# Delta rule: SyncE's order of block loads, and the products with the state as quadrants

**Trace summary.** The page is one execution under the profiler, slowest core; times in us unless marked ns, Lnnn a source line. Parts: engine busy times, 40 slices in busy tenths (PEclk is TensorE's granted clock), DMA queues, the critical chain, the costliest instruction groups (busy, mean ns, idle before and its releaser), DMA issues. The chain is left out here.

```text
span 1696.2 us, 30104 instructions
## 1 busy us (share of the span) xinstructions
PE 1526.3 (90%) x11835; PEld 1338.9 (79%) x11835; DVE 999.6 (59%) x1696; ACT 616.2 (36%) x1101; POOL 674.2 (40%) x809
## 2 busy tenths in 40 slices
PE   5899989999689877667899789999999999999995
PEld 2678889999567656556677689999999999788874
DVE  1661019630466644323434798887777776879895
ACT  2531133331344442112324444343333333544352
POOL 0531023221000036431214449999999997000011
PEclk8999999999799987556699899999999999999998
DMA  8536533230321158333233212222222222976872
GB/s 335 180 123 204 161 96 91 78 92 16 130 81 36 32 169 210 78 89 95 101 115 100 79 45 77 77 77 77 77 77 77 77 77 79 335 261 200 277 242 87
DMA packets 140671, 208.24 MB, mean 123 GB/s; under 512 B 48248, under 2 KB 82344, under 8 KB 137330
## 3 DMA queue, kind: packets, MB, share of 16 engines
q1 hardware_dynamic: 133362, 196.28, 35.8%
q10 hardware_dynamic: 7168, 10.03, 1.7%
HBM read 163.23 MB, written 42.91 MB: 122 GB/s over the span
## 5 line engine op out<-in xcount | busy, mean ns | idle before, releaser
L2999 DVE SCALAR_TENSOR_TENSOR kept<-kept 128x1024 f32<-128x1024 f32 x84 | 149.2, 1776 | 60.8 <-ACT kept L2915 59.3
L3318 POOL TENSOR_SCALAR fd_ss<-fd_ss 128x1 f32<-128x1 f32 (+1 forms) x9 | 4.7, 528 | 234.7 <-ACT fd_junk L3440 234.7
L826 PE MATMUL fp_ps<-h_hi,fp_whi 128*128 128x364 f32 (+1 forms) x384 | 87.4, 336 | 8.5 <-ACT fp_whi L894 8.5
L502 PE MATMUL tp_psZ<-tp_wA,h_hi 128*128 128x512 f32 (+3 forms) x288 | 85.8, 380 | 3.5 <-POOL h_lo L419 2.4
L826 PE MATMUL fp_ps<-h_lo,fp_whi 128*128 128x364 f32 (+1 forms) x384 | 86.1, 333 | 0.0
L2357 PE MATMUL lane<-op_w,h_hi 128*128 128x512 f32 (+1 forms) x252 | 80.0, 399 | 0.0
L826 PEld LDWEIGHTS fp_ps<-h_hi,fp_whi 128*128 128x128 f32 x384 | 67.9, 193 | 9.2 <-ACT fp_whi L894 9.2
L868 POOL TENSOR_TENSOR fp_wlo<-fp_w,fp_whi 128x1024 fp32r<-128x1024 f32 x15 | 38.4, 2561 | 82.3 <-ACT fp_whi L894 82.3
L2861 ACT ACTIVATE fu_whi<-fu_s 128x512 fp32r<-128x512 f32 x40 | 25.3, 632 | 125.8 <-PE lane L2710 83.4
L2710 PE MATMUL lane<-fu_thi,w_hi 128*128 128x272 f32 x320 | 67.1, 291 | 4.3 <-POOL w_lo L2756 4.3
L1189 PE MATMUL fa_psT<-fa_dg,fa_p 128*128 128x128 f32 x432 | 58.6, 287 | 12.9 <-ACT fa_pt L1106 12.9
(11 more groups left out here) (491 smaller groups left out, 4620.0 us busy)
## 6 DMA issues: line engine op xcount, KB each, us to landing
wa<-in_w_ada SPq DMA_DIRECT2D x24, 1024.0 KB, 5.7
w_raw<-in_w_up SPq DMA_DIRECT2D x88, 256.0 KB, 2.7
fd_b<-in_w_down SPq DMA_DIRECT2D x86, 256.0 KB, 3.6
fd_a<-scr_y SPq DMA_DIRECT2D x86, 256.0 KB, 3.8
scr_y<-kept SPq DMA_DIRECT2D x21, 544.0 KB, 4.3
fp_w<-in_w_fm SPq DMA_DIRECT2D x15, 512.0 KB, 3.6
scr_qkv<-fp_y SPq DMA_DIRECT2D x9, 512.0 KB, 3.2
dr_stg<-scr_qkv SPq DMA_DIRECT2D x8, 576.0 KB, 5.8
```

What stands on the lines that cost most here:

```text
L502: last = pe.matmul(psZ[k % 2][0:ROWS[t], 0:n], h[:, kk, cols(t)], w[:, x, kk, :], start=(kk == 0 and m == 0), stop=(kk == KD - 1 and m == 2))
L826: pe.matmul(ps[k][:, n, 0:w], w_hi[:, k, kk, :], h[:, kk, c:c + w], start=(kk == 0 and h is K.h_hi), stop=False)
L2999: one = dve.scalar_tensor_tensor(yp, a, w, yp, ALU.mult, ALU.add)
L3318: pool.tensor_scalar(ss[0:rows, k, 1:2], ss[0:rows, k, 0:1], 1.0 / D, EPS, ALU.mult, ALU.add).then_inc(r_chain, 1)
```

**Starting point.**

| what | value |
|---|---|
| time, median of 3 runs | 1698.13 us (1696.7 to 1703.1) |
| profiled execution | 1697.93 us, span 1696.2 us |
| PE busy over the span | 1526.3 us (90%) |
| 725.7 to 753.3 us of the span: PE busy, granted clock | 14.21 of 27.60 us, 0.50 |
| 770.7 to 786.6 us: PE busy, granted clock | 9.71 of 15.90 us, 0.71 |
| 803 to 819 us: PE busy, granted clock | 15.17 of 16.00 us, 0.50 |

**Task.**

```python
lower = jnp.where(strict, jnp.einsum('bhncd,bhnsd->bhncs', kb, k) * decay, 0.0)
sol = lax.linalg.triangular_solve(lower + jnp.eye(C), rhs, left_side=True, lower=True)
u, w = sol[..., :dv], sol[..., dv:]
def step(S, xs):                       # one chunk after the other
    v_new = u_c - jnp.einsum('bhck,bhkv->bhcv', w_c, S)
    o = jnp.einsum('bhck,bhkv->bhcv', q_c, S) + jnp.einsum('bhcs,bhsv->bhcv', a_c, v_new)
    S = S * gl[..., None, None] + jnp.einsum('bhck,bhcv->bhkv', k_c, v_new)
    return S, o
```

**Change tried.**

`levels` becomes two functions, `first_level` (the four `lt` loads) and `upper_levels` (`l1`, `l2`). In SyncE's loop the `lt` loads of a tile are issued two rounds earlier than its `l1` and `l2` loads, and `again`, `gates`, `solved` and `spread` change places around them. Apart from that, each product of the state with 64 rows by 128 columns of weights becomes two with 64 by 64, so 48 matmuls of an iteration stand in place of 24; the results are the same.

```diff
--- before.py
+++ after.py
@@ -1514,7 +1514,7 @@
                     sp.dma_start(K.scr_T[w].rearrange("i q x -> (i q) x")[o:o + rows], (bt[0:rows, g], btT[0:rows, g % 2])[w].rearrange("p r c -> p (r c)"))\
                         .then_inc(t_out[g], 16)
 
-            def levels(i):
+            def first_level(i):
 
                 k, src = i % 2, K.la_at(i, P, 1)
                 sp.wait_ge(la_out[i % 3], 32 * (i // 3 + 1))
@@ -1524,6 +1524,11 @@
                 for b in range(4):
                     s, t = slice(32 * b, 32 * b + 16), slice(32 * b + 16, 32 * b + 32)
                     sp.dma_start(lt[s, k, :, 16:32], src[s, :, t]).then_inc(lt_in[k], 16)
+
+            def upper_levels(i):
+
+                k, src = i % 2, K.la_at(i, P, 1)
+                sp.wait_ge(la_out[i % 3], 32 * (i // 3 + 1))
                 after(sp, x2_mm, i - 2)
                 for s, t in ((0, 1), (2, 3)):
                     sp.dma_start(l1[row32[s], k], src[row32[s], :, row32[t]]).then_inc(l12_in[k], 16)
@@ -1565,30 +1570,41 @@
                     solved((i - 4) // 2)
                 if i == 5:
                     spread(sp, 0)
-                    levels(1)
+                    first_level(1)
+                    upper_levels(1)
                 if i == 7:
-                    levels(2)
+                    first_level(2)
+                    upper_levels(2)
                 if i >= 6:
                     again(i - 6)
             spread(sp, 2)
+            first_level(3)
             gates(0)
             gates(1)
-            for i in range(3, NP):
-                levels(i)
-                again(i)
-                gates(i - 1)
-                if i == 5:
+            first_level(4)
+            for j in range(NP - 1):
+                if j == 4:
+                    spread(sp, 4)
+                if j + 3 < NP:
+                    again(j + 3)
+                    upper_levels(j + 3)
+                if j == 0:
+                    solved(3)
+                else:
+                    gates(j + 1)
+                if j == 1:
+                    spread(sp, 3)
+                if j + 5 < NP:
+                    first_level(j + 5)
+                if j == 2:
                     sp.wait_ge(s0_set, PAIRS)
                     sp.dma_start(K.s_S, S0[:]).then_inc(s0_out, 16)
-                if i == 7:
+                if j == 3:
+                    solved(4)
+                if j == 4:
                     sp.wait_ge(s0_out, 16)
                     for k in range(2):
                         sp.dma_start(wo_raw[:, k * D:(k + 1) * D], K.w_out_d[:, k]).then_inc(K.wo_in[k], 16)
-                if i in (3, 5):
-                    g = (i + 3) // 2
-                    solved(g)
-                    spread(sp, g)
-            gates(NP - 1)
             sp.wait_ge(s_set, NP)
             sp.dma_start(K.p_S, S[:]).then_inc(s_out, 16)
             sp.wait_ge(s_out, 16)
@@ -1813,8 +1829,9 @@
                     for j in range(PAIRS):
                         for e in range(2):
                             r = half[e]
-                            last = pe.matmul(C[e][:, w * 192 + j * HD:w * 192 + (j + 1) * HD], stg[r, i % 3, (1 - w) * PAIRS + j, :],
-                                             S[r, j, :], start=True, stop=True)
+                            for t in half:
+                                last = pe.matmul(C[e][t, w * 192 + j * HD:w * 192 + (j + 1) * HD], stg[r, i % 3, (1 - w) * PAIRS + j, t],
+                                                 S[r, j, :], start=True, stop=True)
                 last.then_inc(kq_mm, 1)
 
             def new_values(i):
```

**After the run.** The kernel now needs 2.6% less time.

The kernel takes 1656.11 us (median of 4, 1652.81 to 1658.04) against 1699.53 us before, measured beside it: a ratio of 0.9741, 95% interval 0.9715 to 0.9768, so 43 us or 2.6% less. The profiled execution took 1654.93 us, against 1697.93 us.

The account below looks back on a forecast made before the run. The delta rule's loop was taken as bound by in-order PE and the DMAs it meets there. From 1698 us, minus 36 for waits, plus 2 for inverses, minus 5 for state products, gave 1659 us, range 1646 to 1671.

Parts of the forecast that it names:

- The main cause: Delta rule's loop: five PE waits for late-requested first-level blocks; asking two rounds ahead removes almost all of 35.8 us.
- That idle time in the loop would turn into time at the end: Delta rule's loop: no other work fills it and nothing behind starts before it ends, so the 36 us saving reaches the end.
- The strongest rival: SyncE's new order delays upper blocks or inverses some 7 us in each of six iterations: 1704 us; slower given 0.02.
- The 2 us put back for the inverses: POOL's substitution chain: still holds transposes 2.18 us, last inverses spread only just in time for tile 7; costs 2 us.
- The quadrants: State products in the loop, 2.83 us for 24: cutting them into 48 small ones was taken to save 5 us.
- two cases: State products: four quadrants side by side save 1.3 us in each of seven iterations, 9 us; only two save nothing.
- The clock: PE's granted clock, 0.50 in the loop: whether denser work raises it or keeps it low counted as nothing, only widening the range.

**Why the prediction was right in its total, and wrong in several of its terms.**

1659 us were forecast, in a range of 1646 to 1671, and 1656.11 us were measured, against 1699.53 us before.

**The main cause, as forecast.** PE stood idle for 35.8 us in five waits, because SyncE asked for the first-level blocks only behind the output transposes and, for some tiles, the spread of the inverses. In the changed kernel no such wait is left in the loop. With these four loads of each tile moved ahead and nothing else changed, the kernel took 1664.05 us against 1699.53 us, 35.5 us less; with the whole new order but the old products it took 1658.26 us in one run and 1661.55 us in another, 41.3 and 34.2 us less than the kernel before beside it. That idle time in the loop would turn into time at the end held as well: the loop is 44.2 us shorter, the profiled execution 43.0 us. The strongest rival, that the new order of SyncE would delay other blocks by some 7 us in each of six iterations, did not come: no product of the changed loop waits for a DMA. (Seven us in each of six iterations on top of 1659 us would have been 1701 us, where 1704 was stated.)

**The 2 us put back for the inverses did not come.** It was forecast that POOL's substitution would go on holding the transposes, and that the last inverses would be spread only just in time for tile 7. The first held (2.02 us after 2.18). The second cost nothing: the spread was issued at 733.17, the product began at 740.02 with no idle time ahead of it.

**The quadrants: four run at a time, and 5 us was a mean of two cases of which only one could be true.** They were 9 us for four at a time and nothing for two. Four run at a time: 48 products took 0.93 us where 12 in a single quadrant took 0.91. At the granted clock of 0.50, on which the 9 us were worked out, an iteration gains 1.47 us, which is 10.3 us over seven; at 1.00 it gains 0.62 us, which is 4.3 us. The state products fell by 11.0 us in all (19.8 to 8.8), with the rise of the clock in it. That 5 us lies between these values is luck. With the quadrants alone, in the old order, the kernel took 1687.39 us, 12.1 us less than before.

**The clock was counted as nothing, and moved.** Over the loop the granted clock was 0.59 before and 0.80 in the profiled execution after; products that the change does not touch took 11 us less. With the quadrants alone it was 0.73, with the order alone 0.64 and 0.62 in the two profiled executions. That ties the rise to the quadrants in these traces, but executions of the order alone that were not profiled had higher mean clocks and took 1652 to 1660 us, so how often the clock rises without the quadrants stays open. So does whether PE's pauses, described next, help to raise it.

**The term that was missing.** PE now stops for 11.0 us in the middle of groups, with nothing to wait for. The stops lie multiples of about 126.5 products and as many weight loads apart. When the largest store of the loop's first half was all but left out, five of the seven stood at the same instructions (the one right behind the store 2.60 us long, 2.33 before), and two short ones were gone. They moved when 240 small products were added (380 products apart, 12.3 us in all). They do not need the quadrants: with only the four loads moved ahead there were two in the loop, 4.7 us together and 1008 products apart. So PE stops at borders of its instruction stream. Before, there was none in the loop; with the old products and the whole new order one of 1.24 us, in the second run 1.46 us. What sets the length of a stop, and whether other transfers take part in it, is not shown. Nor do shorter stops make a shorter loop by themselves: without the store they came to 8.4 us, and the loop took 92.34 us after 92.43, at a lower clock (0.74).

So the sum came out by luck in its smaller terms: 6 us more from the state products than forecast (quadrants and clock together), 2 us that did not come and 11 us from the other products stood against 11 us of stops and some 3 us of more short waits in other places (35.8 + 22.0 - 13.6 = 44.2 us in the loop, where 39 were forecast).

**What to carry to other kernels.**

An engine that issues its DMAs in order delays a request by all the waits that stand ahead of it, needed or not: compare when a transfer is asked for with when its data were ready, and move the request, not the work (35.5 us here). Where the weights have 64 rows, cutting them to 64 columns and taking the four quadrants in turn paid here: 0.93 us instead of 1.55 at the full clock. The gains of two changes need not add up: the order alone and the quadrants alone saved 34 to 41 and 12 us, both together 43. When idle time disappears from an engine that runs many small instructions, look for "issue" in the middle of groups, and count the instructions between two of them.

**What the runs showed of the hardware that was not expected.**

- In fp32, products with 64 rows by 128 columns of weights that alternate between the row halves did not overlap usefully: 24 took 2.83 us at a granted clock of 0.50, against 1.54 us for 12 in a single quadrant (802.51 us before). At 1.00 the 24 took 1.55 us; cut into quadrants, 48 took 0.93 us.
- PE's stalls at borders of about 253 recorded instructions, at some of the borders and not at others: one to three borders apart in the changed kernel, eight apart with only the first-level loads moved ahead; 0.15 to 3.7 us each.
- One kernel, the order alone, ran between 1652 and 1670 us in ten executions: 1652 to 1660 us at a mean granted clock of 0.940 to 0.948, 1663 to 1670 us at 0.931 to 0.934; a single execution says little about a change of 10 us here.
